# A decoder block's key projections one tile further ahead of the state products, with three key buffers, squares behind the log gates, and own and halo values drained sooner

## The chip, the cores and the metric

One Trainium2 chip, all 8 NeuronCores, one program on each. The time is the device time of the slowest core in microseconds. The cores exchange nothing: each computes 256 of the 2048 rows of the output and repeats what it needs of the rows before its own.

## What is computed

One layer on x (2048 x 1024, float32), then a final RMSNorm. Of the layer:

```python
h = rmsnorm(x, norm_gain)
q_a, k_a, v_a, z_a, q_g, k_g, v_g, z_g, r_g = split(h @ w_in)      # one projection
attn = sliding_window_attention(q_a, k_a, v_a, sinks, rel_bias) * silu(z_a)   # window 128
gk = log_sigmoid(r_g @ w_gate_up + b_gate) / 16
# gated linear attention, 4 heads, keys 64, values 128: a state carried over the whole sequence
#   state <- exp(sum gk) * state + k_to_end^T v ;  o = q_dec @ state + (causal q k^T) v
gla = rmsnorm(o, gla_norm_gain) * silu(z_g)
y = x + concat(attn, gla) @ w_out
```

## The kernel before

Each core owns two tiles of 128 rows (tiles 0 and 1) and sees up to 14 earlier tiles (2 to 15, the nearest first, zeros where there are none). It needs the state at the start of its own rows. For that it doesn't form the values of the earlier tiles: it sums M = x^T K over them (K: keys with norm and decay), 1024 x 256, in four PSUM banks (m_bank), and multiplies by the value weights once, at the end (prefix_state). Products are done in a split form: each float32 operand is written as a high part and a low part, and three matmuls (SPLIT) make one product. The high part is a ScalarE copy with rounding (split_hi, xt_part_hi), or one of VectorE (x_part_hi for even tiles); the low part is VectorE's subtraction (split_lo, xt_part_lo, x_part_lo).

**The prefix loop.** Tiles go in pairs q = 1 to 7 (tiles 2q, 2q+1). For a tile i TensorE does keys_gates(i), 24 matmuls for keys and gate ranks into a bank that keys_out(i) (ScalarE) copies to kx. square_x(i) (ScalarE) sums the squares of x, rstd_step and rank_scale (GpSimd) make the norm and the scaled ranks r_s. Then for a pair: r_transposes(q) (TensorE), ranks_hi (ScalarE), ranks_lo (VectorE), gates(q) (TensorE), log_gate(q) (ScalarE, three functions), log_sigmoid(q) and decay_scan(q) (VectorE), decay_transposes(q) (TensorE), key_decays(q) (ScalarE: two exponentials e_w), weighted_keys(q) (VectorE: product with rr and e_w, and its split kw_s), and state_product(q, s, halves) (TensorE, 24 matmuls for each tile s into m_bank). r_transposes, gates and log_sigmoid of successive pairs share one bank, g_bank, so r_transposes(n) waits for the log_sigmoid before it, and halo_keys_values, which writes there too, for all of them. The order of the pairs' gates is 1 to 6, 0, 7.

**The order is written by hand** on each engine, as one list of calls, and every engine works its list in order. TensorE in iteration q: state products of pair q-1, with r_transposes(q) and gates(q) in between; then a first part of tile 2q+4, decay_transposes(q), its rest, tile 2q+5. In the last two iterations, projections of the own tiles (kvqg0, kvqg1: attention keys, values and GLA queries) take the tiles' place in two halves each (fill). ScalarE in iteration q begins with key_decays(q-1) and has keys_out(2q+2) and keys_out(2q+3) inside, square_x(2q+2) ahead of xt_part_hi(2q+4) and ranks_hi(q). Two own tiles' squares stand at the end of iterations 3 and 5.

**The weights** come in groups of 512 columns (G_KVQG, G_V, G_Q, G_ZA, G_ZG, G_OUT0, G_OUT1), each in four pieces of 512 KB, through w_raw, which holds two pieces: a load waits until the piece two before it is split (w_lo). PIECES says which are split in which iteration; the rest follows behind the prefix. There ScalarE does own_decays_exp (from VectorE's own_decays), splits G_Q, copies M (mt_s), splits two slices of G_ZA, drains key transposes and v0 (vb), and goes on. acc is two banks used in the order of ACC_ORDER: kvqg0, kvqg1, v0, q0, q1, v1, ...; q1 (queries(1)) takes the bank that v0 leaves. kv_out(u) (VectorE) drains kvqg0 (u = 1), kvqg1 (2) and the halo's keys and values (0); all three stand between the splits of G_Q.

SP issues the loads in one list, each with its wait for a free buffer; three of the four key weight pieces are issued by ScalarE.

Of the kernel before, what the change touches and what calls it, by code (L numbers as in the profile page):

```python
# [27 lines left out]
P = 128  # L28
D = 1024
S = 2048  # L30
KT = D // P
# [112 lines left out]
def hybrid_block(nc, xt_first, xt, x, consts, up, w_kr, w_groups, final_norm_gain, out):  # L144
# [3 lines left out]
    with ExitStack() as ctx:  # L148
# [60 lines left out]
        with ExitStack() as scope:  # L209
# [14 lines left out]
            kx = s1("kx", [P, 2, 2, KR])  # L224
# [165 lines left out]
        def kr_home(i):  # L390

            return kg_own[:, i] if i < 2 else kx[:, i // 2 % 2, i % 2]
# [71 lines left out]
        LOADS = [W_EARLY[0:1], W_EARLY[1:2], [], W_EARLY[2:4]] + [W_EARLY[n:n + 1] for n in range(4, 8)]  # L464
        OWN_SQUARES = (3, 5)
        WARM_UP = 24

        def load_w_keys(eng, kt):
            n = w_piece(G_KR, kt)
            dst = w_raw[:, n, :, 0:KR] if n < 2 else x_raw[:, n - 2, 0:2 * KR].rearrange("p (k c) -> p k c", k=2)  # L470
            eng.dma_start(dst, w_kr[n]).then_inc(w_loaded[n] if n < 2 else wkr_loaded[n - 2], 16)

        with nc.Block() as block:
            @block.sync
            def _(sp):
# [22 lines left out]
                def load_w(g, kt):  # L498
                    n = w_piece(g, kt)
                    sp.wait_ge(w_lo, 2 * n - 2 if n >= 6 else split_count(G_KR, 2 * (n - 4) + 1))  # L500
                    sp.dma_start(w_raw[:, n % 2], w_groups[g - 1, kt // 2]).then_inc(w_loaded[n % 2], 16)

                sp.dma_start(const[:], consts).then_inc(const_loaded, 16)
                load_xt_halves(0)
                load_w_keys(sp, 4)
# [12 lines left out]
                for q in range(PAIRS):  # L518
                    if q in (1, 4):
                        load_x_own(q // 4)  # L520
# [201 lines left out]
            def _(act):  # L722
                load_w_keys(act, 0)
                load_w_keys(act, 2)
                load_w_keys(act, 6)
# [27 lines left out]
                def keys_out(i):  # L753

                    act.wait_ge(kr_filled, i + 1)
                    if i >= 6:
                        act.wait_ge(kw_lo, 2 * (i // 2) - 4)
                        act.wait_ge(r_ready, ranked(i - 4))
# [70 lines left out]
                log_gate(1)  # L829
                square_x(4)  # L830
                square_x(5)
# [10 lines left out]
                for q in range(2, PAIRS):  # L842
# [5 lines left out]
                    if q < PAIRS - 1:  # L848
                        square_x(2 * q + 2)
                    if 2 * q + 4 < STEPS:  # L850
                        xt_part_hi(2 * q + 4)
                    ranks_hi(q)
                    if q + 1 < PAIRS:
                        keys_out(2 * q + 2)
                    log_gate(q)
                    if q + 1 < PAIRS:
                        square_x(2 * q + 3)
                    if 2 * q + 5 < STEPS:
                        xt_part_hi(2 * q + 5)
                    x_part_hi(2 * q + 1)  # L860
                    if q + 1 < PAIRS:
                        keys_out(2 * q + 3)
# [201 lines left out]
            def _(dve):  # L1064
# [40 lines left out]
                def kv_out(u):  # L1105
# [5 lines left out]
                    else:  # L1111
                        use = f"kvqg{u - 1}"
                        wait_acc_data(dve, use)
                        src, done = acc[u - 1], acc_drained[u - 1]
# [33 lines left out]
                def weighted_keys(q):  # L1148

                    keys = kx[:, q % 2, :, 0:GKW]  # L1150
# [64 lines left out]
                xt_part_lo(7)  # L1215
                dve.wait_ge(ident_set, 6)
# [3 lines left out]
                for q in range(2, PAIRS):  # L1220
                    weighted_keys(q - 1)
                    if q == PAIRS - 1:
                        log_sigmoid(0)
                        own_scan()
                    for g, kt in PIECES[q][0:1] if q == PAIRS - 1 else PIECES[q]:
                        split_lo(dve, g, range(kt, kt + 2))
                    ranks_lo(q)
                    if 2 * q + 4 < STEPS:
                        xt_part_lo(2 * q + 4)
                    x_part_hi(2 * q)  # L1230
                    x_part_lo(2 * q)
                    log_sigmoid(q)
                    decay_scan(q)
                    if 2 * q + 5 < STEPS:
                        xt_part_lo(2 * q + 5)
# [7 lines left out]
                weighted_keys(PAIRS - 1)  # L1243
                own_decays()
# [183 lines left out]
                kv_out(1)  # L1428
                split_lo(dve, G_Q, range(2, HALF))
                kv_out(2)  # L1430
                split_lo(dve, G_Q, range(HALF, KT))
                kv_out(0)
# [70 lines left out]
            def _(pe):  # L1503
# [276 lines left out]
                def fill(q, first):  # L1780
# [169 lines left out]
```

## Time and profile before

| | before |
|---|---|
| runs, us | 235.8, 236.62, 250.11; median 236.62 |
| profiled execution | 235.09 us; span of core 3 233.3 |
| spans of the 8 cores | 227.3 to 233.3 us |
| TensorE busy | 213.8 us, 92% |
| VectorE, ScalarE, GpSimd busy | 163.4, 147.7, 66.3 us |
| mean granted clock, core 3 | 0.975 |
| moved by DMA | 37.24 MB, 160 GB/s |

The profile is of core 3, the slowest. Line numbers are those of the kernel before: L1520 keys_gates, L1533 r_transposes, L1542 gates, L1554 decay_transposes, L1569 state_product, L1590 project, L1599 halo, L1622 key_transposes, L1700 queries; L446 split_hi, L456 split_lo, L751 square_x, L759 keys_out, L839 key_decays. A timeline row is start, duration, engine, line, operation, tiles and shapes, the count where several are merged, and in brackets the idle time before and what ended it. A wait is read at the instruction that stood still; the engine that was being waited for has to be followed in its own timeline.

### The profile page before, as it was taken

Reading aid. Unit: us, or ns where it says so; the run is one execution under the profiler, and the core shown is the slowest. Engines: PE = TensorE matmul, PEld = TensorE weight load, DVE = VectorE, ACT = ScalarE, POOL = GpSimd, SP = SyncE. Lnnn points to the kernel's source line nnn. Section 1 sums busy time; section 2 is a strip of 40 time slices with the busy share of each in tenths; the row PEclk is TensorE's granted clock in tenths of the full one; section 3 lists DMA queues with packets and bytes.
Section 4 is the critical chain, followed back from the end, with each engine's and each line's share of the span. In section 5 each row is a group of like instructions: output and inputs, shape, how many; then the busy total and the mean of one; then the engine's idle time right before and its main releaser. Section 6 shows DMA issues by size and latency. Waiting matters only on the chain.

```text
span 233.3 us, 4900 instructions; the slowest of 8 cores (227.3 to 233.3 us)
## 1 busy us (share of the span) xinstructions
PE 213.8 (92%) x1452; PEld 194.7 (83%) x1452; DVE 163.4 (70%) x289; ACT 147.7 (63%) x299; POOL 66.3 (28%) x103
## 2 busy tenths in 40 slices
PE   3599988589999999998899999999999999999990
PEld 3499988589999999997879979989986776888890
DVE  4382765388997979976776866679996949746532
ACT  2465677376796869874474465567649995936421
POOL 4001514254566545953000000400001135232110
PEclk9859999979999999999999999999999999999998
DMA  5988999745766953350022369735633412394022
GB/s 61 291 259 248 313 277 300 275 105 178 229 212 232 307 150 132 96 177 1 1 90 93 111 168 194 249 101 162 188 96 90 139 44 65 117 265 190 0 90 90
DMA packets 13161, 37.24 MB, mean 160 GB/s; under 512 B 1352, under 2 KB 4304, under 8 KB 13136
## 3 DMA queue, kind: packets, MB, share of 16 engines
q1 hardware_dynamic: 12304, 35.91, 50.1%
q10 hardware_dynamic: 832, 1.03, 1.8%
q8 instruction: 12, 0.20, 0.4%
q14 instruction: 13, 0.11, 0.2%
HBM read 35.87 MB, written 1.06 MB: 158 GB/s over the span
## 4 chain that ended last, share of the span: by engine, by line
PE 73%; DMA 10%; DVE 5%; ACT 5%; issue 4%; POOLq 0%; ACTq 0%; SPq 0%; DVEq 0%
PE acc L1590 22%; PE acc L1520 14%; PE m_bank L1569 12%; DMA x_raw<-x 5%; PE acc L1700 5%; PE m_bank L1520 4%; DMA w_raw<-w_kr 3%; PE m_bank L1634 2%; PE m_bank L1617 2%; DMA w_raw<-w_groups 2%; PE m_bank L1717 2%; PE sfx L1736 2%; DVE w_slot L456 1%; PE sfx L1765 1%; PE acc L1765 1%
## 5 line engine op out<-in xcount | busy, mean ns | idle before, releaser
L1590 PE MATMUL acc<-w_slot,xt_own 128*128 128x512 f32 x192 | 47.7, 398 | 0.0
L1569 PE MATMUL m_bank<-kw_s,x_s 128*128 128x256 f32 x336 | 45.0, 290 | 0.8 <-DVE kw_s L1168 0.8
L1569 PEld LDWEIGHTS m_bank<-kw_s,x_s 128*128 128x128 f32 x336 | 42.8, 197 | 1.2 <-issue 0.9
L456 DVE SCALAR_TENSOR_TENSOR w_slot<-w_raw,const,w_slot 128x512 fp32r<-128x512 f32 x48 | 34.8, 769 | 11.5 <-ACT w_slot L446 11.5
L1590 PEld LDWEIGHTS acc<-w_slot,xt_own 128*128 128x128 f32 x192 | 35.0, 188 | 8.0 <-issue 0.8
L446 ACT ACTIVATE w_slot<-w_raw,const 128x512 fp32r<-128x512 f32 x46 | 30.3, 715 | 15.6 <-DMA w_raw<-w_groups 15.6
L1520 PE MATMUL acc<-wkr,xt_s 128*128 128x272 f32 x240 | 32.0, 290 | 0.0
L1520 PEld LDWEIGHTS acc<-wkr,xt_s 128*128 128x128 f32 x240 | 30.7, 188 | 0.0
L599 POOL TENSOR_SCALAR ms<-ss 128x1 f32<-128x1 f32 x16 | 7.1, 443 | 50.2 <-ACT junk L751 49.8
L1082 DVE TENSOR_TENSOR xt_s<-xt_raw,xt_s 128x1024 fp32r<-128x1024 f32 x13 | 15.8, 1218 | 7.3 <-ACT xt_s L733 7.2
L1102 DVE TENSOR_TENSOR x_s<-x_raw,x_s 128x1024 fp32r<-128x1024 f32 x14 | 17.2, 1225 | 1.3 <-ACT x_s L775 0.5
L751 ACT ACTIVATE junk<-x_raw 128x1024 bf16<-128x1024 f32 x14 | 14.7, 1048 | 4.7 <-DMA x_raw<-x 4.6
L1590 PE MATMUL acc<-w_slot,mix_t 128*128 128x512 f32 x72 | 17.1, 395 | 0.0
L617 POOL TENSOR_SCALAR r_s<-kx,rstd 128x48 f32<-128x48 f32 x14 | 16.0, 1146 | 2.2 <-ACT kx L759 2.1
L733 ACT ACTIVATE xt_s<-xt_raw 128x1024 fp32r<-128x1024 f32 x13 | 13.7, 1050 | 4.2 <-DMA xt_raw<-xt 4.2
L1590 PEld LDWEIGHTS acc<-w_slot,mix_t 128*128 128x128 f32 x72 | 13.5, 188 | 3.1
L602 POOL TENSOR_TENSOR rstd<-ms,neg_half 128x1 f32<-128x1 f32 x16 | 14.4, 900 | 2.7 <-POOL ms L599 0.5
L680 POOL TENSOR_SCALAR bias<-bias,const 128x1024 f32<-128x1024 f32 x1 | 2.9, 2862 | 41.4 <-DMA bias<-bias_lines 41.4
L1520 PE MATMUL acc<-wkr,xt_own 128*128 128x272 f32 x48 | 9.3, 368 | 2.9 <-DVE xt_own L1087 2.9
L1700 PE MATMUL acc<-xt_own,w_slot 128*128 128x256 f32 x96 | 11.8, 284 | 0.0
L1520 PEld LDWEIGHTS acc<-wkr,xt_own 128*128 128x128 f32 x48 | 8.7, 262 | 3.4 <-issue 3.3
L1700 PEld LDWEIGHTS acc<-xt_own,w_slot 128*128 128x128 f32 x96 | 11.6, 192 | 0.0
(196 smaller groups left out, 358.4 us busy)
## 6 DMA issues: line engine op xcount, KB each, us to landing
w_raw<-w_groups SPq DMA_DIRECT2D x28, 512.0 KB, 4.0
xt_raw<-xt SPq DMA_DIRECT2D x14, 512.0 KB, 7.0
x_raw<-x SPq DMA_DIRECT2D x14, 512.0 KB, 5.3
xt_raw<-xt_first SPq DMA_DIRECT2D x4, 256.0 KB, 9.0
x_own<-x SPq DMA_DIRECT2D x2, 512.0 KB, 8.8
bias<-bias_lines SPq DMA_DIRECT2D x1, 1024.0 KB, 9.5
y_flat<-x SPq DMA_DIRECT2D x1, 1024.0 KB, 7.7
out<-probs_t SPq DMA_DIRECT2D x2, 320.0 KB, 2.3
```

Source lines behind the costliest of these rows:

```text
L446: nc.scalar.activation(w_home(g)[:, 0, kt, :], w_raw_at(g, kt), ACT.Copy, scale=w_gain(g, kt)).then_inc(w_hi, 1)
L456: nc.vector.scalar_tensor_tensor(out=w_home(g)[:, 1, kt, :], in0=w_raw_at(g, kt), scalar=w_gain(g, kt), in1=w_home(g)[:, 0, kt, :].bitcast ...
L602: nc.gpsimd.tensor_tensor(rstd[:, cols], ms[:, cols], neg_half[:, 0:1], ALU.pow)\
L617: nc.gpsimd.tensor_scalar(r_s[:, turn(q) % 2, s, :].rearrange("p (b c) -> p b c", c=32)[:, 0:3, 0:GR], kr_home(i)[:, GKW:KR].unsqueeze(1). ...
L733: nc.scalar.activation(xt_split(i)[:, 0], xt_raw[:, i % 3], ACT.Copy).then_inc(xt_hi, 1)
L751: nc.scalar.activation(junk[:], src, ACT.Square, accum_out=ss[:, i:i + 1]).then_inc(ss_ready, 1)
L1082: nc.vector.tensor_tensor(xt_split(i)[:, 1], xt_raw[:, i % 3], xt_split(i)[:, 0].bitcast(F32), ALU.subtract).then_inc(xt_lo, 1)
L1102: nc.vector.tensor_tensor(x_s[:, i % 2, 1, :], x_raw[:, i % 4, :], x_s[:, i % 2, 0, :].bitcast(F32), ALU.subtract).then_inc(x_lo, 1)
L1520: last = nc.tensor.matmul(dst, src[:, a, kt, :], wkr[:, w, kt, :], start=(kt == 0 and n == 0), stop=(kt == KT - 1 and n == 2))
L1569: last = nc.tensor.matmul(m_bank[kt // 2][:, kt % 2 * GKW:kt % 2 * GKW + GKW], x_s[:, s, a, kt * P:(kt + 1) * P], kw_s[:, w, s, :], start= ...
L1590: last = nc.tensor.matmul(acc[b][:, :], src, w_home(g)[:, w, kt, :], start=(kt == 0 and n == 0), stop=(kt == KT - 1 and n == 2))
L1700: last = nc.tensor.matmul(acc[acc_no(use) % 2][:, c * 2 * P:(c + 1) * 2 * P], w_home(G_Q)[:, w, kt, first:first + P], xt_own[:, :, a, kt, ...
```

## The change

- kx gets a third pair buffer; keys_out(i) then waits for the pair three before.
- TensorE projects tile 8 ahead of the loop (7/8 of it ahead of decay_transposes(1)), and in iteration q tiles 2q+5 and 2q+6 in place of 2q+4 and 2q+5. The halves of kvqg0 and kvqg1 move up by one place; halo_keys_values goes ahead of decay_transposes(7), and half of v0 between that and the last state product.
- ScalarE: square_x(2q+2) goes behind log_gate(q) and xt_part_hi(2q+6), square_x(2q+3) behind keys_out(2q+5), at the end of the iteration.
- VectorE: ranks_lo(7) goes ahead of own_scan and the splits; kv_out(1) ahead of log_sigmoid(7), kv_out(2) and kv_out(0) behind weighted_keys(7), ahead of own_decays.
- Loads: all key weights from SP, the first ahead of the own tiles' halves; G_KVQG's first two pieces and x_own one or two places later.

The diff, cut to its core:

```diff
-            kx = s1("kx", [P, 2, 2, KR])
+            kx = s1("kx", [P, 3, 2, KR])
...
-        LOADS = [W_EARLY[0:1], W_EARLY[1:2], [], W_EARLY[2:4]] + [W_EARLY[n:n + 1] for n in range(4, 8)]
+        LOADS = [[], [], W_EARLY[0:2], W_EARLY[2:4]] + [W_EARLY[n:n + 1] for n in range(4, 8)]
...
                 sp.dma_start(const[:], consts).then_inc(const_loaded, 16)
+                load_w(G_KR, 0)
                 load_xt_halves(0)
-                load_w_keys(sp, 4)
+                load_w(G_KR, 2)
+                load_w(G_KR, 4)
+                load_w(G_KR, 6)
                 load_xt_halves(1)
...
-                    if q in (1, 4):
+                    if q in (2, 4):
                         load_x_own(q // 4)
...
             def _(act):
-                load_w_keys(act, 0)
-                load_w_keys(act, 2)
-                load_w_keys(act, 6)
...
                     act.wait_ge(kr_filled, i + 1)
-                    if i >= 6:
-                        act.wait_ge(kw_lo, 2 * (i // 2) - 4)
-                        act.wait_ge(r_ready, ranked(i - 4))
+                    if i >= 8:
+                        act.wait_ge(kw_lo, 2 * (i // 2) - 6)
+                        act.wait_ge(r_ready, ranked(i - 6))
...
                 log_gate(1)
+                keys_out(6)
+                xt_part_hi(8)
                 square_x(4)
+                keys_out(7)
                 square_x(5)
...
-                    if q < PAIRS - 1:
+                    if 2 * q + 5 < STEPS:
+                        xt_part_hi(2 * q + 5)
+                    ranks_hi(q)
+                    if 2 * q + 4 < STEPS:
+                        keys_out(2 * q + 4)
+                    log_gate(q)
+                    if 2 * q + 6 < STEPS:
+                        xt_part_hi(2 * q + 6)
+                    if q + 1 < PAIRS:
                         square_x(2 * q + 2)
-                    if 2 * q + 4 < STEPS:
-                        xt_part_hi(2 * q + 4)
-                    ranks_hi(q)
-                    if q + 1 < PAIRS:
-                        keys_out(2 * q + 2)
-                    log_gate(q)
+                    x_part_hi(2 * q + 1)
+                    if 2 * q + 5 < STEPS:
+                        keys_out(2 * q + 5)
                     if q + 1 < PAIRS:
                         square_x(2 * q + 3)
-                    if 2 * q + 5 < STEPS:
-                        xt_part_hi(2 * q + 5)
-                    x_part_hi(2 * q + 1)
-                    if q + 1 < PAIRS:
-                        keys_out(2 * q + 3)
                     if q in OWN_SQUARES:
...
                 xt_part_lo(7)
+                xt_part_lo(8)
...
                         log_sigmoid(0)
+                        ranks_lo(q)
                         own_scan()
                     for g, kt in PIECES[q][0:1] if q == PAIRS - 1 else PIECES[q]:
                         split_lo(dve, g, range(kt, kt + 2))
-                    ranks_lo(q)
-                    if 2 * q + 4 < STEPS:
-                        xt_part_lo(2 * q + 4)
+                    if q < PAIRS - 1:
+                        ranks_lo(q)
+                    if 2 * q + 5 < STEPS:
+                        xt_part_lo(2 * q + 5)
                     x_part_hi(2 * q)
                     x_part_lo(2 * q)
+                    if q == PAIRS - 1:
+                        kv_out(1)
                     log_sigmoid(q)
                     decay_scan(q)
-                    if 2 * q + 5 < STEPS:
-                        xt_part_lo(2 * q + 5)
+                    if 2 * q + 6 < STEPS:
+                        xt_part_lo(2 * q + 6)
...
                 weighted_keys(PAIRS - 1)
+                kv_out(2)
+                kv_out(0)
                 own_decays()
...
                 split_lo(dve, G_Q, range(2))
-                kv_out(1)
-                split_lo(dve, G_Q, range(2, HALF))
-                kv_out(2)
-                split_lo(dve, G_Q, range(HALF, KT))
-                kv_out(0)
+                split_lo(dve, G_Q, range(2, KT))
...
                 keys_gates(7)
+                keys_gates(8, early)
                 decay_transposes(1)
+                keys_gates(8, rest)
                 for q in range(2, PAIRS):
-                    if q == 2:
-                        r_transposes(q)
                     state_product(q - 1, 0, (0,))
-                    if 2 < q < PAIRS - 1:
+                    if q < PAIRS - 1:
                         r_transposes(q)
                     state_product(q - 1, 0, (1,))
-                    if q == PAIRS - 1:
+                    if q < PAIRS - 1:
+                        gates(q)
+                        state_product(q - 1, 1, (0, 1))
+                    else:
                         r_transposes(q)
                         state_product(q - 1, 1, (0,))
                         gates(q)
                         state_product(q - 1, 1, (1,))
+                    if q < PAIRS - 2:
+                        keys_gates(2 * q + 5, early)
+                        decay_transposes(q)
+                        keys_gates(2 * q + 5, rest)
+                        if 2 * q + 6 < STEPS:
+                            keys_gates(2 * q + 6)
+                        else:
+                            kvqg(0, True)
+                    elif q == PAIRS - 2:
+                        kvqg(0, False)
+                        decay_transposes(q)
+                        r_transposes(0)
+                        kvqg(1, True)
+                        gates(0)
                     else:
-                        gates(q)
-                        state_product(q - 1, 1, (0, 1))
-                    fill(q, True)
-                    decay_transposes(q)
-                    if q == PAIRS - 2:
-                        r_transposes(0)
-                    fill(q, False)
-                    if q == PAIRS - 2:
-                        gates(0)
-                    if 2 * q + 5 < STEPS:
-                        keys_gates(2 * q + 5)
-                halo_keys_values()
+                        kvqg(1, False)
+                        halo_keys_values()
+                        decay_transposes(q)
+                project("v0", G_V, 0, range(HALF))
                 for s in range(2):
                     state_product(PAIRS - 1, s, (0, 1))
 
 
-                project("v0", G_V, 0)
+                project("v0", G_V, 0, range(HALF, KT))
```

## Rows read from the trace of the kernel before

**Rows 1.** the longest waits of TensorE, core 3: total, times, longest (us)

```profile
PE g_bank L1542 <- DVE r_t L1193: 2.6, 2, 1.8
PE g_bank L1533 <- POOL r_s L617: 2.3, 1, 2.3
...
PE sfx L1554 <- DVE since L1139: 0.5, 1, 0.5
PE sfx L1622 <- DVE va L1119: 0.4, 1, 0.4
```

**Rows 2.** timeline of ScalarE, then of TensorE, ahead of SP(6); start, duration, [idle before]

```profile
108.36 0.63 ACT L839 ACTIVATE e_w<-sfx 128x256 f32<-128x256 f32 x2
...
110.70 3.10 PE L1569 MATMUL m_bank<-kw_s,x_s 128*128 128x256 f32 x24 [0.77 <-DVE kw_s L1168]
```

**Rows 3.** window: length, busy PE PEld DVE ACT POOL, granted clock, DMA, GB/s

```profile
60.00:80.00 20.00, 20.00 (x166) 19.98 (x166) 17.34 (x26) 16.60 (x29) 12.93 (x18) 1.00 0.76 232
...
48.00:51.00 3.00, 3.00 (x16) 3.00 (x15) 2.86 (x4) 2.38 (x4) 1.44 (x1) 0.50 0.42 91
```

**Rows 4.** timeline of ScalarE: 44 us; end of iteration q = 3

```profile
44.59 1.06 ACT L751 ACTIVATE junk<-x_raw 128x1024 bf16<-128x1024 f32 x1 [3.84 <-DMA x_raw<-x]
...
67.29 0.37 ACT L759 ACTIVATE kx<-acc 128x272 f32<-128x272 f32 x1
67.56 1.04 ACT L751 ACTIVATE junk<-x_own 128x1024 bf16<-128x1024 f32 x1
...
68.61 0.63 ACT L839 ACTIVATE e_w<-sfx 128x256 f32<-128x256 f32 x2
```

**Rows 5.** timeline of TensorE at tile 5

```profile
29.81 1.75 PE L1520 MATMUL m_bank<-wkr,xt_s 128*128 128x272 f32 x12 [0.69 <-DVE xt_s L1082]
```

**Rows 6.** timeline of TensorE: decT(1); tiles 8 and 9; SP(2); gates(3)

```profile
39.40 0.60 PE L1554 MATMUL sfx<-ident,since 128*128 128x128 f32 x4
...
55.28 3.63 PE L1520 MATMUL acc<-wkr,xt_s 128*128 128x272 f32 x27
58.75 1.60 PE L1569 MATMUL m_bank<-kw_s,x_s 128*128 128x256 f32 x12
...
61.84 0.41 PE L1542 MATMUL g_bank<-r_t,up_s 128*128 128x256 f32 x2
```

**Rows 7.** timeline of VectorE at the start of iteration q = 3

```profile
58.04 2.73 DVE L456 SCALAR_TENSOR_TENSOR w_slot<-w_raw,const,w_slot 128x512 fp32r<-128x512 f32 x4
61.20 0.42 DVE L1193 TENSOR_TENSOR r_t<-g_bank,r_t 32x256 fp32r<-32x256 f32 x1 [0.43 <-ACT r_t L794]
```

**Rows 8.** timeline of ScalarE (ranks_hi(7)), then of VectorE (log_sigmoid(7))

```profile
114.17 0.39 ACT L794 ACTIVATE r_t<-g_bank 128x256 fp32r<-128x256 f32 x1 [0.82 <-PE g_bank L1533]
...
119.08 0.69 DVE L1128 SCALAR_TENSOR_TENSOR ls<-g_bank,l_abs 128x512 f32<-128x512 f32 x1 [0.94 <-ACT l_abs L787]
```

**Rows 9.** busy time in windows: VectorE from own_scan through x_part_lo(14); kv_out(1)

```profile
113.10:118.10 5.00, 4.22 (x35) 4.04 (x35) 4.83 (x6) 1.79 (x4) 0.00 (x0) 1.00 0.26 87
129.60:130.70 1.10, 1.10 (x12) 1.10 (x11) 1.10 (x5) 0.40 (x1) 0.00 (x0) 1.00 0.00 0
```

**Rows 10.** timeline of TensorE, then ScalarE, then VectorE, end of the prefix

```profile
117.98 2.97 PE L1590 MATMUL acc<-w_slot,xt_own 128*128 128x512 f32 x12
121.49 0.63 PE L1554 MATMUL sfx<-ident,since 128*128 128x128 f32 x4 [0.55 <-DVE since L1139]
...
140.12 11.76 PE L1700 MATMUL acc<-xt_own,w_slot 128*128 128x256 f32 x96
...
127.45 2.55 ACT L446 ACTIVATE w_slot<-w_raw,const 128x512 fp32r<-128x512 f32 x4
...
142.34 0.69 ACT L995 ACTIVATE vb<-acc,rstd 128x512 f32<-128x512 f32 x1
...
122.28 1.41 DVE L456 SCALAR_TENSOR_TENSOR w_slot<-w_raw,const,w_slot 128x512 fp32r<-128x512 f32 x2
...
156.16 1.41 DVE L1295 SCALAR_TENSOR_TENSOR probs<-m_bank,rq,bias 128x512 f32<-128x512 f32 x2
```

More of the change, by code:

```diff
@@ L390, in kr_home @@
         def kr_home(i):
-            return kg_own[:, i] if i < 2 else kx[:, i // 2 % 2, i % 2]
+            return kg_own[:, i] if i < 2 else kx[:, i // 2 % 3, i % 2]
         def kr_bank(i):
@@ L463, in hybrid_block @@
         PIECES = [[], [], [], W_EARLY[0:2], W_EARLY[2:3], W_EARLY[3:4], W_EARLY[4:6], W_EARLY[6:8]]
-        LOADS = [W_EARLY[0:1], W_EARLY[1:2], [], W_EARLY[2:4]] + [W_EARLY[n:n + 1] for n in range(4, 8)]
+        LOADS = [[], [], W_EARLY[0:2], W_EARLY[2:4]] + [W_EARLY[n:n + 1] for n in range(4, 8)]
         OWN_SQUARES = (3, 5)
         WARM_UP = 24
[L468 to L471, printed above, removed]
         with nc.Block() as block:
@@ L499, in load_w @@
                     n = w_piece(g, kt)
+                    if g == G_KR:
+                        dst = w_raw[:, n, :, 0:KR] if n < 2 else x_raw[:, n - 2, 0:2 * KR].rearrange("p (k c) -> p k c", k=2)
+                        sp.dma_start(dst, w_kr[n]).then_inc(w_loaded[n] if n < 2 else wkr_loaded[n - 2], 16)
+                        return
                     sp.wait_ge(w_lo, 2 * n - 2 if n >= 6 else split_count(G_KR, 2 * (n - 4) + 1))
@@ L1113, in kv_out @@
                         wait_acc_data(dve, use)
+                        dve.wait_ge(rr_ready, squared(u - 1))
                         src, done = acc[u - 1], acc_drained[u - 1]
@@ L1148, in weighted_keys @@
                 def weighted_keys(q):
-                    keys = kx[:, q % 2, :, 0:GKW]
+                    keys = kx[:, q % 3, :, 0:GKW]
                     dve.wait_ge(kr_moved, 2 * q + 2)
@@ L1778, in _, with kvqg @@
                 early, rest = range(KT - 1), range(KT - 1, KT)
-                def fill(q, first):
-                    if 2 * q + 4 < STEPS:
-                        keys_gates(2 * q + 4, early if first else rest)
-                    else:
-                        t = q - (PAIRS - 2)
-                        project(f"kvqg{t}", G_KVQG, t, range(HALF) if first else range(HALF, KT))
+                def kvqg(t, first):
+                    project(f"kvqg{t}", G_KVQG, t, range(HALF) if first else range(HALF, KT))
                 keys_gates(3)
```

## The prediction

> **What bounds the kernel now.** I read the waits of TensorE first, then its timeline around each wait, then the timelines of ScalarE and VectorE at the same places. TensorE is the bound. Its waits in the loop over the preceding tiles (call it the prefix) are few: gates(2) waits 1.8 us and gates(7) 0.8 (the two of the L1542 row), r_transposes(2) waits 2.3, decay_transposes(7) 0.5, the key transposes 0.4 [rows 1]; SP(6) waits 0.8 for its weighted keys [rows 2]. (SP(q) is the state product of pair q, "decT(q)" decay_transposes(q), e_w(q) the two exponentials of key_decays(q).) Between 60 and 80 us it has no gap at all [rows 3]. The first hole has a price behind it: the granted clock reads 0.50, the 1.2 GHz level, for the 3 us from 48 [rows 3].
>
> The cause of the 1.8 us is in ScalarE's timeline: it sat 3.84 us before square_x(6), for a transfer, until 44.59, with xt_part_hi(8) and ranks_hi(2) behind it in order [rows 4]. So the change aims at real waits. The question is what its new orders make late.
>
> **The start.** The key weights move from ScalarE's queue to SP's. Today the stretch ends on a transfer: TensorE waits 0.69 us at 29.81 for tile 5, whose load has all the earlier ones in front [rows 5]. The same bytes precede tile 5 afterwards. An earlier first matmul is worth about 1 us at most if tile 5 is on time, a sparser tile 0 at half clock costs about as much; I take nothing, with 1 us either way. The Trainium skill (Trainium Kernel Development and Optimization, Key Constraints) says that transfers from all queues share the same 16 DMA engines and interleave; by it, too, the move alters which bytes come first and not how many come.
>
> **The first hole.** decT(1) starts at 39.40 [rows 6]. Afterwards 21 of tile 8's 24 matmuls go ahead of it (2.7 us, at 3.47 / 27 = 0.129 each from 55.28 to 58.75), then 3 (0.39), so TensorE is through at about 42.8. e_w(1) starts about then, as soon as decT(1) is drained, and SP follows e_w by 2.34 (108.36 to 110.70 [rows 2]): 45.15. A hole of 2.35 us is back, in place of 2.34, and with it, I assume, the half clock. What goes is the 1.84: the x loads of tile 6 now stand ahead of 1.5 MB of w and x_own, and ranks_hi(2) ahead of square_x(6).
>
> **The middle, pairs 2 to 5.** Here is the step that I think decides. Today e_w(q) is the first thing ScalarE does after decT(q), and SP follows 27 matmuls later: 55.28 to 58.75, 3.47 us [rows 6]. Afterwards ScalarE's order ends an iteration with keys_out(2q+5), square_x(2q+3), and only then key_decays(q). And keys_out(2q+5) waits for tile 2q+5, whose last 3 matmuls are behind decT(q). On the old times: matmuls done at 55.28 + 0.39, 0.26 (an estimate; bounds 0 and 0.5) for their drain and the signal, so keys_out at 55.93; 0.27 to the square, 1.05 for the square (67.29, 67.56, 68.61 [rows 4]): e_w at 57.25, SP at 59.59 by the 2.34. TensorE is there at 58.75. A wait of 0.84 us before SP(2) and SP(4). Ahead of SP(3) and SP(5) an own square of 1.05 (OWN_SQUARES 3 and 5) stands in the same place: 1.89, and for SP(5), which has 12 wide matmuls of kvqg0 before it in place of 24 of a tile, about 2.1. Sum 5.7 us. The nearest rows bound one such wait from 0 (if the signal and the chain of weighted_keys took 0.84 less) to 1.3.
>
> A second effect: weighted_keys now ends 0.3 us after SP's start instead of 0.7 before it (the splits behind it start at 58.04, SP at 58.75). At q = 3 and 6 four splits of 2.73 us follow, then ranks_lo (0.42, row at 61.20 [rows 7]), so rt_lo comes at about SP + 3.5; gates wanted it at SP + 3.09 (61.84 [rows 6]). 2 x 0.45 = 0.9 us, between 0 and 2.
>
> The moves of xt_part and of the third kx buffer I cost at nothing: tile 2q+6 is wanted some 9.6 us after SP's start and its low part is ready by about 8; without that cover each would cost its 1.2 us split. kx's third buffer only takes away a wait.
>
> **The end of the prefix.** Half of kvqg0 and then half of kvqg1 (2.8 us each) stand one place earlier, so SP(6) starts 2.9 us later in the count of work; its wait of 0.8 stays. ranks_lo(7) jumps own_scan and splits: it follows ranks_hi, which ran at SP(6) + 3.47 (114.17 [rows 8]), at SP(6) + 4.3, and gates(7)'s wait of 0.8 goes. But then own_scan, two splits and the two x steps run on VectorE before log_sigmoid(7): 4.83 us less the 0.42 of ranks_lo, and kv_out(1), 1.10 us [rows 9], before its own 0.69 [rows 8]. It ends near SP(6) + 10.7. Halo_keys_values, now ahead of decT(7), waits for just that (g_bank); TensorE reaches it at (117.98 - 110.70) - 0.78 + 2.85 = 9.35 [rows 2, 10]. Wait 1.4 us (0 to 2.5). decT(7) then has its scan, and its wait of 0.5 goes. SP(7) is covered by the half of v0.
>
> **The stream of weights after the prefix.** ScalarE splits G_Q only after own_decays_exp, and VectorE now does kv_out(2) and kv_out(0) (1.10 + 0.8 us) before own_decays. Today G_Q's split starts 5.96 us after decT(7) (121.49 to 127.45); afterwards 5.96 + 1.9 less the 0.8 us that weighted_keys(7) waited behind the splits at 122.28: 7.1 [rows 10]. From there the v0 eviction (vb) ends 15.6 us later today (142.34 + 0.69 [rows 10]), paced by loads into the two buffers of w_raw; with the second pair split sooner, 15.0. So vb is done at decT(7) + 22.1. queries(1) needs it (acc0). TensorE's own work from decT(7) to there: 0.4 + 2.8 + 5.8 + 2.8 + 0.65 + 5.8 = 18.2 (queries: half of 11.76 [rows 10]). **Wait 3.9 us.** Cover today: halo and half of kvqg1 stood behind decT(7). Then scores(0,4) needs bias_max(0,0), at 28.7 us after G_Q's split today (156.16), some 27 afterwards; TensorE has it at 27.4 and wants its first eviction 0.75 after: 0.4 us (0 to 1.7). The 0.4 us before the key transposes goes. Everything behind keeps its distance to TensorE: no row shows a wait there.
>
> **The clock.** A wait of near 4 us is longer than the 2.3 us behind which the clock reads 0.50. I add one spell: 1.75 us lost, of which about 0.5 is absorbed before scores(0,4): 1.2. [...]
>
> **Sum.** Gone: 1.84 + 0.78 + 0.5 + 0.4 = 3.6. New: 5.7 + 0.9 + 1.4 + 3.9 + 0.4 + 1.2 = 13.5. Net +9.9 on core 3's profiled execution of 235.1 us, which lies 1.5 under the median of 236.6 and 0.7 under the other quick run (235.8). From about 235.7 as the usual time: 245.5 us.
>
> **Rivals.**
> - *It does as meant (faster).* Tile 8 fills the hole, all listed waits go, with the half clock: 2.3 + 3.6 + 1.7 less a little, 228 to 230 us. Its point: e_w would have to start no later than 1.5 us after decT(q), and G_Q's split no later than 126.5. For it: the cause of the 1.8 us is really removed. Against: the order of key_decays behind the square. Chance 0.07.
> - *The middle is covered.* If weighted_keys is quicker than 2.34 or the square earlier, only the end counts: 245.5 - 5.7 - 0.9 = 239. Chance 0.14.
> - *The end is covered.* If decT(7) or the loads are quicker than counted, only the middle: 245.5 - 1.4 - 3.9 - 0.4 - 1.2 = 238.6. Chance 0.13.
> - *Half clock at each of the longer waits* (SP(3), SP(5), halo): 1.7 for two of them, 249. For it, the 2.3 us hole shows it; against, those waits are shorter. Chance 0.12.
> - My forecast, 242 to 248: 0.54.
>
> **Numbers.** Range 238 to 250. A change of 2% is about what can be told here. Faster than 231.9: 0.05. Within 2%: the two covered cases, a share of small sizes: 0.27. Slower than 241.3: 0.68.
>
> **What would show it.** In the profile after: TensorE's waits at L1569 for kw_s, some 6 to 7 us in all, the longest near 2, with e_w directly behind a square in ScalarE's timeline; a wait of the halo matmuls for ls; a wait of queries' second half for vb near 4 us. The forecast is wrong if e_w still starts within 1 us of decT, or if G_Q's split starts before 130 us.

## The result, and the profile after

| | before | after |
|---|---|---|
| median of all runs, us | 236.29 | 251.22 |
| undisturbed runs, us | 235.80 to 236.62 | 250.44 to 251.72 |
| profiled execution, us (span of its slowest core) | 235.1 (233.3, core 3) | 251.72 (249.9, core 2) |
| spans of the eight cores, us | 227.3 to 233.3 | 241.7 to 249.9 |
| TensorE busy on that core, us | 213.8 | 219.2 |

In some executions the cores of one die run at a lower clock and the time is longer; the ranges of undisturbed runs and all ratios leave these out. The ratio is 1.065 [1.061, 1.069]: slower, as forecast, but by 15 us and not by 10, and 1.2 us above the upper end of the range.

The waits of TensorE after, core 2 (total, times, longest, in us); they answer to [rows 1]:

```profile
PE m_bank L1575 <- DVE kw_s L1171: 8.8, 6, 2.3
PE m_bank L1723 <- DVE probs L1305: 4.3, 1, 4.3
...
PE acc L1706 <- DVE w_slot L456: 3.0, 2, 2.7
```

What is to be seen: the waits of gates(2), gates(7), r_transposes(2), decay_transposes(7) and the key transposes are gone. In their place six state products wait for weighted keys (L1575), the halo projection for ls, the queries for weights (L1706), and scores(0,4) (L1723), which had none on this scale before (at most 0.6 us, on core 4), is the longest of them.

TensorE's timeline at these places (start, duration, [idle before and its releaser]), core 2:

```profile
28.78 1.74 PE L1526 MATMUL m_bank<-wkr,xt_s 128*128 128x272 f32 x12 [1.80 <-DVE xt_s L1084]
...
44.37 2.90 PE L1575 MATMUL m_bank<-kw_s,x_s 128*128 128x256 f32 x12 [2.19 <-DVE kw_s L1171]
...
59.65 1.67 PE L1575 MATMUL m_bank<-kw_s,x_s 128*128 128x256 f32 x12 [0.75 <-DVE kw_s L1171]
...
74.88 2.72 PE L1575 MATMUL m_bank<-kw_s,x_s 128*128 128x256 f32 x12 [2.06 <-DVE kw_s L1171]
...
90.16 1.67 PE L1575 MATMUL m_bank<-kw_s,x_s 128*128 128x256 f32 x12 [0.89 <-DVE kw_s L1171]
...
105.16 2.37 PE L1575 MATMUL m_bank<-kw_s,x_s 128*128 128x256 f32 x12 [2.33 <-DVE kw_s L1171]
...
130.96 3.05 PE L1605 MATMUL g_bank<-w_slot,xt_halo 128*128 128x256 f32 x24 [1.56 <-DVE ls L1131]
133.85 0.60 PE L1560 MATMUL sfx<-ident,since 128*128 128x128 f32 x4
...
155.38 5.98 PE L1706 MATMUL acc<-xt_own,w_slot 128*128 128x256 f32 x48 [2.69 <-DVE w_slot L456]
...
172.34 2.04 PE L1723 MATMUL m_bank<-k2t,q2t 128*128 128x256 f32 x8 [4.32 <-DVE probs L1305]
...
181.87 0.60 PE L1623 MATMUL g_bank<-ident,probs 128*128 128x128 f32 x4
```

The first row is tile 5, the next five are SP(1) to SP(5). The short waits (0.75, 0.89) and the long ones (2.06, 2.33) alternate as forecast: the two long ones are those with an own square ahead of e_w (the 2.19 of SP(1) is the first hole). The twelve matmuls behind a short wait take 1.67 us, those behind a long one 2.4 to 2.9: the clock has fallen. The windows say so outright (columns as in [rows 3]; the granted clock is the third number from the end):

```profile
46.00:49.00 3.00, 3.00 (x20) 3.00 (x20) 0.64 (x2) 0.67 (x2) 0.00 (x0) 0.70 0.36 141
75.00:79.00 4.00, 4.00 (x22) 4.00 (x23) 1.62 (x3) 1.01 (x3) 0.01 (x1) 0.57 0.94 275
106.00:110.00 4.00, 4.00 (x24) 4.00 (x23) 2.31 (x4) 0.38 (x1) 2.08 (x2) 0.60 0.56 156
155.00:161.00 6.00, 5.62 (x47) 5.65 (x48) 3.96 (x7) 2.54 (x5) 0.00 (x0) 1.00 0.92 175
172.00:177.00 5.00, 4.66 (x22) 4.69 (x23) 4.89 (x10) 3.42 (x11) 0.00 (x0) 0.50 0.49 116
```

Behind SP(1), SP(3) and SP(5) and behind scores(0,4) part of the stretch, or all of it, runs at the 0.50 level; behind the 2.69 us wait of the queries (155 to 161) it does not. That holds for core 2. In the same execution the half rate follows SP(1), SP(3) and SP(5) on six of the eight cores each, not always the same six, and the second half of the queries on seven: all but core 2. So on core 0 (the same 48 matmuls took 5.98 us above):

```profile
154.01 7.47 PE L1706 MATMUL acc<-xt_own,w_slot 128*128 128x256 f32 x48 [2.69 <-DVE w_slot L456]
```

ScalarE's timeline shows where the middle waits come from, answering to [rows 4], core 2:

```profile
69.96 0.40 ACT L758 ACTIVATE kx<-acc 128x272 f32<-128x272 f32 x1 [1.38 <-PE acc L1526]
70.25 1.05 ACT L750 ACTIVATE junk<-x_raw 128x1024 bf16<-128x1024 f32 x1
...
71.48 1.06 ACT L750 ACTIVATE junk<-x_own 128x1024 bf16<-128x1024 f32 x1
...
72.54 0.64 ACT L841 ACTIVATE e_w<-sfx 128x256 f32<-128x256 f32 x2
```

decT(3) runs at 68.78, e_w only at 72.54; SP(3) follows e_w by 2.34 us, the distance of [rows 2].

**The account,** core 2 after against core 3 before. New waits: SP(2) to SP(5) 6.0, halo 1.6, queries 3.0, scores(0,4) 4.3. Half clock behind SP(3) and SP(5): 3.0, as from their start to that of the projection behind them it is 7.79 and 7.77 us, and 6.26 at SP(4), which ran at the full rate. Half clock behind scores(0,4): 2.5, as from 172.34 to 181.87 it is 9.53 us, and 7.07 for the same matmuls before. (The one behind SP(1) has its like in before.) Less 3.6 of old waits and 0.3 of small ones. Less 1.0 at the start: tile 5 waits 1.80 us in place of 0.69 and still starts at 28.78, where before had 29.81. That is 15.5; the spans differ by 249.9 - 233.3 = 16.6, so 1.1 us stays unexplained.

### The profile page after: what moved, and what is told of

Same layout as the page of the kernel before. It is cut to its first block, busy times and chain, and to the rows that moved or that the text cites. A ratio compares the mean times of both kernels' runs of the same rounds, so it can differ in the third digit from the quotient of the medians.

```text
span 249.9 us, 4898 instructions; the slowest of 8 cores (241.7 to 249.9 us)
## 1 busy us (share of the span) xinstructions
PE 219.2 (88%) x1452; PEld 198.9 (80%) x1452; DVE 163.6 (65%) x289; ACT 148.3 (59%) x299; POOL 55.1 (22%) x103
## 4 chain that ended last, share of the span: by engine, by line
PE 58%; DMA 13%; DVE 10%; issue 8%; ACT 6%; SPq 2%; ACTq 0%; DVEq 0%; POOLq 0%
PE acc L1596 17%; PE m_bank L1575 15%; PE acc L1526 8%; DMA xt_raw<-xt 7%; DMA w_raw<-w_groups 6%; PE m_bank L1640 3%; DVE w_slot L456 2%; PE m_bank L1623 2%; PE m_bank L1723 2%; PE sfx L1742 1%; ACT junk L750 1%; PE m_bank L1526 1%; PE sfx L1560 1%; PE g_bank L1605 1%; DVE kw_s L1171 1%
## 5 line engine op out<-in xcount | busy, mean ns | idle before, releaser
L1575 PE MATMUL m_bank<-kw_s,x_s 128*128 128x256 f32 x336 | 48.2, 302 | 8.8 <-DVE kw_s L1171 8.8
L1575 PEld LDWEIGHTS m_bank<-kw_s,x_s 128*128 128x128 f32 x336 | 45.4, 206 | 10.3 <-issue 10.2
L1526 PE MATMUL acc<-wkr,xt_s 128*128 128x272 f32 x240 | 32.6, 290 | 0.0
L1526 PEld LDWEIGHTS acc<-wkr,xt_s 128*128 128x128 f32 x240 | 30.8, 188 | 0.3 <-issue 0.2
L601 POOL TENSOR_SCALAR ms<-ss 128x1 f32<-128x1 f32 x16 | 5.4, 335 | 75.2 <-ACT junk L750 74.8
L1706 PE MATMUL acc<-xt_own,w_slot 128*128 128x256 f32 x96 | 12.2, 285 | 3.0 <-DVE w_slot L456 3.0
L1706 PEld LDWEIGHTS acc<-xt_own,w_slot 128*128 128x128 f32 x96 | 11.7, 191 | 3.4 <-issue 3.4
L604 POOL TENSOR_TENSOR rstd<-ms,neg_half 128x1 f32<-128x1 f32 x16 | 13.6, 847 | 2.7 <-POOL ms L601 0.5
L1160 DVE SCALAR_TENSOR_TENSOR kx<-kx,rr,e_w 128x256 f32<-128x256 f32 x14 | 6.2, 485 | 11.6 <-ACT e_w L841 11.6
L793 ACT ACTIVATE r_t<-g_bank 128x256 fp32r<-128x256 f32 x8 | 3.1, 384 | 15.1 <-PE g_bank L1539 15.1
L1526 PE MATMUL m_bank<-wkr,xt_s 128*128 128x272 f32 x72 | 9.7, 291 | 1.8 <-DVE xt_s L1084 1.8
```

What stands on the lines that cost most here:

```text
L604: nc.gpsimd.tensor_tensor(rstd[:, cols], ms[:, cols], neg_half[:, 0:1], ALU.pow)\
L1526: last = nc.tensor.matmul(dst, src[:, a, kt, :], wkr[:, w, kt, :], start=(kt == 0 and n == 0), stop=(kt == KT - 1 and n == 2))
L1575: last = nc.tensor.matmul(m_bank[kt // 2][:, kt % 2 * GKW:kt % 2 * GKW + GKW], x_s[:, s, a, kt * P:(kt + 1) * P], kw_s[:, w, s, :], start= ...
L1706: last = nc.tensor.matmul(acc[acc_no(use) % 2][:, c * 2 * P:(c + 1) * 2 * P], w_home(G_Q)[:, w, kt, first:first + P], xt_own[:, :, a, kt, ...
```

## The experiments

Each run stands beside runs of the kernel before on the same chip. Before read 236.3 in the session of the result, and 235.0, 235.1 and 234.3 in the three sessions below, so 251.22 is worth 1.2 to 2 us less beside these; the ratios carry the comparison.

**1. own_late:** the own squares of pairs 3 and 5 behind key_decays instead of ahead.

```diff
                     key_decays(q - 1)
+                    if q - 1 in OWN_SQUARES:
+                        square_x(OWN_SQUARES.index(q - 1))
...
                         square_x(2 * q + 3)
-                    if q in OWN_SQUARES:
-                        square_x(OWN_SQUARES.index(q))
```

> The changed kernel with one edit on ScalarE: the two own squares (iterations 3 and 5) go behind key_decays instead of ahead of it. Theory (order on ScalarE: e_w waits behind the squares, and the granted clock falls after a wait near 2 us or more): the waits for kw_s before SP(3) and SP(5) fall from 2.06 and 2.33 to about 1.0 and 1.3 us, those before SP(2) and SP(4) stay at 0.75 and 0.89, and no half clock follows SP(3) and SP(5); 2.1 us of wait and 3.5 us of half clock less, 251 to about 245.5. If the clock falls after 1 us waits too: 249. Rival (the weight stream behind the prefix sets the end, whatever the middle does): waits shrink, and the time stays near 251.

Measured 245.22, ratio 1.047 [1.037, 1.057] against 1.065: 6 us less, 4.1 by the ratios. On core 6, TensorE's waits:

```profile
PE m_bank L1575 <- DVE kw_s L1171: 6.3, 6, 2.2
PE m_bank L1723 <- DVE probs L1305: 3.7, 1, 3.7
...
PE acc L1706 <- ACT vb L997: 3.2, 1, 3.2
```

The waits of SP(3) and SP(5) fell from 2.06 and 2.33 to 0.82 and 1.09, near SP(2)'s 0.89. The two squares are 2.1 us of work; the gain is about twice that, since the half clock behind the two long waits is gone too (twelve matmuls of each now take 1.66 and 1.67 us). The last row has ACT vb where after had DVE w_slot: the queries' second half waits for both, and this run shows the eviction that the prediction named coming last.

**2. sq_ahead:** own_late, and the square of tile 2q + 3 ahead of keys_out(2q + 5).

```diff
-                    if 2 * q + 5 < STEPS:
-                        keys_out(2 * q + 5)
                     if q + 1 < PAIRS:
                         square_x(2 * q + 3)
+                    if 2 * q + 5 < STEPS:
+                        keys_out(2 * q + 5)
```

> As own_late, and square_x(2q+3) goes ahead of keys_out(2q+5), so that nothing but keys_out stands between decay_transposes and e_w. Theory: e_w starts about 1.3 us after decT in place of 2.4, the kw_s waits before SP(2) to SP(5) (6.0 us in the changed kernel) fall to 0.3 or less, with no half clock after them: 251 less 6 less 3.5, about 241.5. Rival (something else delays weighted_keys, such as VectorE's queue): the waits stay above 3 us and the time above 246. Rival (the end is set by the loads alone): 249 or more.

Measured 241.19, ratio 1.029 [1.019, 1.039]. ScalarE, then TensorE, core 2, at the same place as above:

```profile
65.05 1.04 ACT L750 ACTIVATE junk<-x_raw 128x1024 bf16<-128x1024 f32 x1
...
66.54 0.40 ACT L758 ACTIVATE kx<-acc 128x272 f32<-128x272 f32 x1 [0.35 <-PE acc L1526]
66.83 0.66 ACT L841 ACTIVATE e_w<-sfx 128x256 f32<-128x256 f32 x2
```

```profile
65.36 0.60 PE L1560 MATMUL sfx<-ident,since 128*128 128x128 f32 x4
...
69.21 1.67 PE L1575 MATMUL m_bank<-kw_s,x_s 128*128 128x256 f32 x12
```

The square runs in the time in which ScalarE waited for tile 2q + 5, e_w comes 1.5 us behind decT(3), where after had 3.8, and SP(3) has no wait (of SP(2) to SP(5) only SP(4) keeps one, 0.74). The two reorderings together take back 10 of the 15 us (8.4 by the ratios), more than the 5.7 that the prediction gave the waits of the middle: the rest is the clock, 3.0 in the account. The projections one tile ahead and the third kx buffer are still in this kernel, so this part of the loss is not theirs alone; it needs ScalarE's order.

**3. decays_early:** own_decays ahead of weighted_keys(7), kv_out(2) and kv_out(0).

```diff
+                own_decays()
                 weighted_keys(PAIRS - 1)
                 kv_out(2)
                 kv_out(0)
-                own_decays()
```

> The changed kernel with own_decays ahead of weighted_keys(7) and of kv_out(2) and kv_out(0) on VectorE. Theory (the stream of weight splits behind the prefix is started too late by VectorE's queue): the first split of G_Q starts 3.7 us sooner after decT(7), its low part about 2 us sooner; the wait in queries falls from 3.0 to about 1, the wait of scores(0,4) shrinks by up to 1 more; 251 to about 248.5. Rival (the bias transfer, behind which the third piece of G_ZA waits, decides the wait of scores(0,4) alone): the wait there grows by what queries gain, and the time moves under 1 us.

Its six executions read 248.4 and 254.3 to 256.5 us: too little for a verdict on the time. The waits in its profiled execution can be read on the first die, cores 0 to 3, whose mean granted clock (0.96 to 0.98) is about that of after (0.96 to 0.97). Core 0:

```profile
PE m_bank L1723 <- DVE probs L1305: 4.7, 1, 4.7
...
PE acc L1706 <- DVE w_slot L456: 1.3, 1, 1.3
```

Over cores 0 to 3 the queries wait 1.3, 1.4, 0 and 0.2 us, where after has 4.3, 4.2, 3.0 and 3.4; scores(0,4) waits 4.7, 3.0, 1.7 and 3.6, where after has 2.6, 1.7, 4.3 and 0. So the theory holds for the queries, and on three of the four cores the rival holds for what comes behind: much of the gain turns up again at scores(0,4). Run 5 tries the same edit on a cleaner base.

**4. before_loads:** the kernel before with nothing but the change's load order.

```diff
-        LOADS = [W_EARLY[0:1], W_EARLY[1:2], [], W_EARLY[2:4]] + ...
+        LOADS = [[], [], W_EARLY[0:2], W_EARLY[2:4]] + ...
...
-                load_w_keys(act, 0)
...
+                load_w_keys(sp, 0)
                 load_xt_halves(0)
+                load_w_keys(sp, 2)
                 load_w_keys(sp, 4)
+                load_w_keys(sp, 6)
...
-                    if q in (1, 4):
+                    if q in (2, 4):
```

> The kernel before with the change's loads alone: all key weights from SP in the new order, G_KVQG's first pieces and x_own one place later. Theory: x of tile 6 lands some 4 us sooner, ScalarE's 3.8 us wait and with it the 1.8 us wait of gates(2) on the slow cores go, and the rest stays: 236.0 to about 234. Rival (the new load order is part of the loss, by a later first tile or half clock in it): 237 or more.

Measured 233.99, ratio 0.997 [0.991, 1.003]: no harm from the loads. Core 0, TensorE's waits:

```profile
PE g_bank L1533 <- POOL r_s L620: 3.0, 1, 3.0
...
PE g_bank L1542 <- DVE r_t L1193: 1.0, 1, 1.0
```

gates(2) waits 1.0 in place of 1.84, but r_transposes(2) just ahead of it waits 3.0 in place of 2.3 [rows 1]: most of what the earlier load took from the one wait went to the other. (That is so on four of the eight cores; on the other four r_transposes(2) still waits 2.3 to 2.4.) So the 1.84 was not worth its full size by itself.

**5. end_decays:** sq_ahead, with own_decays ahead of weighted_keys(7) and the two drains behind the first low split of G_Q.

```diff
+                own_decays()
                 weighted_keys(PAIRS - 1)
-                kv_out(2)
-                kv_out(0)
-                own_decays()
...
                 split_lo(dve, G_Q, range(2))
+                kv_out(2)
+                kv_out(0)
                 split_lo(dve, G_Q, range(2, KT))
```

> sq_ahead with the start of the weight stream put right: own_decays ahead of weighted_keys(7), kv_out(2) and kv_out(0) behind the low parts of G_Q's first two slices (as before the change). Theory (the weight stream sets the time from queries on, and VectorE's queue starts it late): the first G_Q split starts about 3.5 us sooner behind decT(7), the 3.0 to 4.6 us waits in queries go, those of scores(0,4) (0 to 3.2 by core) shrink by half; 241.2 to about 236.5. Rival (the bias transfer decides at scores(0,4)): queries' wait moves there, and the time stays above 240.

Measured 237.45, ratio 1.012 [1.002, 1.021], 3.7 us below sq_ahead. ScalarE of this run, core 3, then of sq_ahead, core 2:

```profile
126.75 0.66 ACT L841 ACTIVATE e_w<-sfx 128x256 f32<-128x256 f32 x2 [5.07 <-PE sfx L1560]
...
128.77 2.68 ACT L446 ACTIVATE w_slot<-w_raw,const 128x512 fp32r<-128x512 f32 x4
```

```profile
124.72 0.66 ACT L841 ACTIVATE e_w<-sfx 128x256 f32<-128x256 f32 x2 [5.05 <-PE sfx L1560]
...
130.76 2.55 ACT L446 ACTIVATE w_slot<-w_raw,const 128x512 fp32r<-128x512 f32 x4
```

From e_w(7) to the split of G_Q it is 2.0 us in place of 6.0, and the queries' wait is gone (on core 1 0.9 us stays). So the stream of weights did hang on VectorE's order behind decT(7). The wait at scores(0,4) did not shrink by half as expected: it grew on six of the eight cores, from 0 to 3.2 us in sq_ahead to 0.8 to 3.2 here.

**6. end_full:** end_decays, with decT(7) ahead of the halo projection and kv_out(1) behind the scan of pair 7.

```diff
+                    log_sigmoid(q)
+                    decay_scan(q)
                     if q == PAIRS - 1:
                         kv_out(1)
-                    log_sigmoid(q)
-                    decay_scan(q)
...
+                        decay_transposes(q)
                         halo_keys_values()
-                        decay_transposes(q)
```

> end_decays with decay_transposes(7) ahead of halo_keys_values again, and kv_out(1) behind decay_scan(7). Theory: the 1.6 us wait of the halo for ls goes over into a wait of decT(7) for its scan of the same size, and decT(7) comes 2.5 us sooner, as the halo's 2.9 us then stand behind it: the weight stream starts 2 us sooner against TensorE's work. About 1 us faster than end_decays, 235.5. Rival (no wait on the stream is left there): the same time as end_decays.

Measured 237.31, ratio 1.012 [1.002, 1.022]: nothing gained. Core 7, TensorE's waits:

```profile
PE m_bank L1723 <- DVE probs L1303: 2.2, 1, 2.2
...
PE sfx L1560 <- DVE since L1142: 2.1, 1, 2.1
```

The halo's 1.6 us turned into 2.1 at decT(7), which needs the scan that comes behind the log-sigmoid; the halo work that stood between them had been its cover.

**7. warm:** after, with 18 transposes of the identity (results unused) ahead of SP(1), SP(3) and SP(5).

```diff
+                    if q - 1 in (1, 3, 5):
+                        pe.wait_ge(ls_ready, turn(q - 1) + 1)
+                        for _ in range(18):
+                            nc.tensor.transpose(g_bank[:, 0:P], ident[:], ident[:])
                     state_product(q - 1, 0, (0,))
```

> The changed kernel with 18 transposes of the identity into the free half of g_bank ahead of SP(1), SP(3) and SP(5), which fill most of the 2.1 to 2.3 us that TensorE waits there; nothing waits for them. Theory (a half-clock spell of 1.7 us follows each of the three waits): the same waits for weighted keys, partly filled, no granted clock of 0.5 behind them, 251.2 to about 246. Rival (the lost clock is absorbed behind, at the weight stream): under 1 us.

Measured 247.15, ratio 1.052 [1.040, 1.065]: 4.1 us below after, 2.9 by the ratios. Windows over two of the three places, core 7:

```profile
70.00:76.00 6.00, 5.87 (x51) 5.66 (x50) 3.59 (x9) 4.31 (x9) 2.62 (x8) 1.00 0.75 229
100.00:108.00 8.00, 7.61 (x64) 7.22 (x63) 6.94 (x13) 4.99 (x11) 4.52 (x7) 1.00 0.37 108
```

The clock reads 1.00 at all three places on all eight cores. The orders on ScalarE and VectorE are those of after, so the weighted keys come no sooner. This isolates the clock's share: 2.9 to 4.1 us for the three places, with a ratio whose interval overlaps that of after slightly.

**8. bias_first:** sq_ahead, with the bias transfer issued ahead of G_ZA's second piece instead of behind it.

```diff
                 load_w(G_ZA, 0)
-                load_w(G_ZA, 2)
                 sp.wait_ge(line_stored, 16)
...
                 load_bias(0, bias_loaded)
+                load_w(G_ZA, 2)
```

> sq_ahead with the 1 MB bias transfer issued ahead of G_ZA's second piece instead of behind it, some 3 us sooner. Theory (on the slowest cores the bias, and the third G_ZA piece behind it in the queue, set the wait of scores(0,4)): that wait (3.2 us on core 2) falls to 1 or less, 241.2 to about 239.5. Rival (the second piece is now late instead, and with it the eviction of q0 and v1): 241 or more.

Measured 244.58, ratio 1.040 [1.031, 1.050], 3.4 us above sq_ahead, 2.6 by the ratios, whose intervals overlap. The wait at scores(0,4) is gone, and another has come one stage earlier (waits, core 1):

```profile
PE acc L1596 <- DVE q2t L1287: 3.6, 1, 3.6
...
PE acc L1706 <- ACT vb L997: 3.6, 1, 3.6
```

Bias and weights come through one stretch of transfers; whichever is put first, the other is late. The edit moves the wait and does not shorten it, as the rival had it.

**9. loads_warm:** before_loads, with the same 18 transposes ahead of r_transposes(2). **10. full_warm:** end_full, with the fill ahead of SP(1), and on VectorE log_sigmoid(7), its scan and kv_out(1) ahead of tile 14's x steps.

> before_loads with 18 transposes of the identity into the free g_bank ahead of r_transposes(2), in the 2.3 to 3 us hole of TensorE at 40 us. Theory (the half-clock spell behind that hole costs 1.7 us, and nothing behind absorbs it): no granted clock of 0.5 in the 40s, 233.9 (233.4 where nothing disturbs) to about 232. Rival (SP(1) and gates(2) then wait for ranks, or the weight stream at scores(0,4), which has under 1 us to spare, takes it back): 233 to 234.

> end_full with the same 18 transposes ahead of SP(1), and with log_sigmoid(7) ahead of the two x steps of tile 14 on VectorE. Theory: the half clock behind SP(1) goes (1.7 us) and the 2.1 us wait of decT(7) goes over into one of about 1 us at SP(7): 237.3 to about 234.8. Rival (scores(0,4), which waits 1 to 2 us for the bias on the slow cores, takes it back): 236.5 or more.

loads_warm measured 232.56, ratio 0.990 [0.985, 0.995]: the lowest time of the study, 1% below before; its interval overlaps that of before_loads. TensorE on core 7, then before_loads on core 0:

```profile
38.69 2.13 PE L1801 MATMUL g_bank<-ident 128*128 128x128 f32 x18
41.86 0.41 PE L1533 MATMUL g_bank<-ident,r_s 128*128 128x128 f32 x2 [1.03 <-POOL r_s L620]
42.19 3.10 PE L1569 MATMUL m_bank<-kw_s,x_s 128*128 128x256 f32 x24
```

```profile
40.99 0.66 PE L1533 MATMUL g_bank<-ident,r_s 128*128 128x128 f32 x2 [3.00 <-POOL r_s L620]
41.33 4.27 PE L1569 MATMUL m_bank<-kw_s,x_s 128*128 128x256 f32 x24
```

The hole is as long (2.13 + 1.03 against 3.00), but SP(1)'s first half takes 3.10 in place of 4.27. On none of the eight cores does the clock fall there.

full_warm measured 237.35, ratio 1.013 [1.007, 1.018], the same as end_full. Its scores(0,4) on core 1:

```profile
158.75 1.38 PE L1726 MATMUL m_bank<-k2t,q2t 128*128 128x256 f32 x8 [3.15 <-DVE probs L1306]
```

TensorE arrives 3.3 us sooner than in end_full's profiled execution (155.60 against 158.88), waits 3.15 in place of 2.20, and starts 2.3 sooner. So that pair of executions shows a part of what was won in front paid back here, not all. That execution of end_full was its slowest (239.53); why the medians are equal, no run shows.

## Why the prediction was right or wrong

- **What bounds the kernel, and the direction: right.** TensorE stays the bound, and the slower time comes from the new orders of ScalarE and VectorE, shown by runs 1, 2 and 5, each of which changes orders alone.
- **The middle, 5.7 us: right** in the waits' mechanism and size: 0.75, 2.06, 0.89 and 2.33 make 6.03 (forecast 0.84, 1.89, 0.84, 2.1).
- **Gates behind the splits, 0.9: missed.** gates(3) and gates(6) show no wait. The lower bound held.
- **The first hole, 2.35: right** (2.19), with the half clock on six of the eight cores. What goes (3.6 us) did go in the change. Run 4, though, shows that the load order alone moves most of gates(2)'s wait to r_transposes(2). In after r_transposes(2) stands behind half of SP(1) and ranks_hi(2) ahead of square_x(6), and neither wait is left; the hole itself stands ahead of SP(1). Which of the new orders does it, no run tells apart.
- **Halo, 1.4: right** (1.56). My reading of it was too narrow all the same: run 6 puts decT(7) first and finds 2.1 us there. The late log-sigmoid is the cause, and both operations queue behind it.
- **Queries, 3.9: right in mechanism,** 3.0 in size. The split of G_Q starts 6.8 us behind decT(7) (forecast 7.1), and vb is evicted 14.5 us behind that (forecast 15.0). On core 2 the last low part of G_Q ends 0.1 us behind vb, so the row names w_slot; on cores 1, 4 and 7 it names vb.
- **scores(0,4), 0.4 with an upper bound of 1.7: the first failing term.** It measured 4.32 on the slowest core. I took the distance from G_Q's split to the first eviction as 27 us; it was 30.8. The bias transfer and what is queued behind it took longer than on the core that I read. From its issue (SP) to its first use (GpSimd, which waits for nothing else) it took, in after on core 2:

```profile
152.09 0.39 SPq L544 DMA_DIRECT2D bias<-bias_lines  x1
...
164.66 2.86 POOL L682 TENSOR_SCALAR bias<-bias,const 128x1024 f32<-128x1024 f32 x1 [45.66 <-DMA bias<-bias_lines]
```

  12.6 us; on core 6 it was 7.7. Over the eight cores of after it is 7.7 to 12.6 us, and the wait at scores(0,4) follows it: none on the four cores with 9.7 us or less, 1.7 to 2.6 us at 10.7 to 11.6, 4.3 at 12.6. Nor is that new. In the kernel before it was 7.5 (core 2) to 12.3 us, the 12.3 being on core 4:

```profile
136.05 0.38 SPq L542 DMA_DIRECT2D bias<-bias_lines  x1
...
148.32 2.86 POOL L680 TENSOR_SCALAR bias<-bias,const 128x1024 f32<-128x1024 f32 x1 [43.86 <-DMA bias<-bias_lines]
```

  and core 4 is the one core of before with a wait at scores(0,4), 0.6 us. I priced the stretch from core 3, where the transfer took 9.7 us. The third piece of G_ZA stands behind it in the queue, and in after ScalarE waits 6.4 us for that piece on core 2:

```profile
165.89 1.35 ACT L446 ACTIVATE w_slot<-w_raw,const 128x512 fp32r<-128x512 f32 x2 [6.37 <-DMA w_raw<-w_groups]
```

  On core 2 this piece decides, and not the bias itself: the bias is ready at 167.52, and VectorE starts the first eviction at 171.44, behind the drain of the queries and a split, which queue behind the piece.

- **The clock, 1.2: the second failing term.** It cost 5.5 on core 2. I put the one spell behind the queries. It came there on seven cores, but not on core 2, the slowest. The waits of SP(3) and SP(5), to which I gave a chance of 0.12 as a rival, brought the half clock too, and so did scores(0,4); run 7 shows the price. The rows of before had told of it, and I misread them. On core 3 the 24 matmuls behind the 2.34 us hole ran at the full rate, and the 0.50 of [rows 3] begins behind the 1.84 us wait of gates(2):

```profile
42.68 3.11 PE L1569 MATMUL m_bank<-kw_s,x_s 128*128 128x256 f32 x24
47.62 0.67 PE L1542 MATMUL g_bank<-r_t,up_s 128*128 128x256 f32 x2 [1.84 <-DVE r_t L1193]
```

  So a wait shorter than the 1.89 and 2.1 us that I forecast had the half clock behind it, and "those waits are shorter" was no argument. (On the other seven cores the same 24 matmuls took 4.36 to 4.60 us, right behind the hole.) The Trainium skill (TensorE: Matmul & The Clock Gate, Part 1) has idleness bring the half rate back. The waits of 2.06 and 2.33 us agree; the longer one of 2.69 on core 2 does not, so length alone doesn't decide here.
- **The start, 0 with 1 either way: at the edge of its bound.** Tile 5 waits 1.80 in place of 0.69, but all ahead of it is earlier, and it starts 1.0 us sooner than before.
- **The sum.** Known terms off by little: +0.3, -0.9, +0.2, -0.9. Missed: +3.9 at scores(0,4), +4.3 of clock, -1.0 at the start; small ones -0.3, and 1.1 unexplained. The net of 9.9 becomes 16.6, and 235.1 + 16.6 is the profiled 251.7. The range ended at 250 because it took in the fourth rival (249) but no second cost beside it.

Open: what decays_early is worth in time by itself; what makes the bias transfer take 8 us on one core and 12 on another, as no run varies the other cores' traffic; and the 2.2 to 3 us that end_decays, end_full and full_warm still lie above before. The wait at scores(0,4) has that size on the profiled core in all three (3.0, 2.2 and 3.2), and run 8 argues for it, but no run took the bias transfer away.

## What to carry to other kernels

On an engine that works in order, nothing but what is already due should stand between a transpose's landing and the operation that the next large group of matmuls waits for: 1 us of squares there cost 1 us of TensorE at each pair, and on most cores its clock besides. Work brought forward gains only if the transfer-paced stream behind it comes forward too; and the transfer is to be priced on its worst core, not on the slowest core's row, since the time is the maximum over cores. A hole of 2 us that can't be closed can be filled with dummy transposes that end before the real work is ready: that alone was worth 1 us or more a place.

## What the runs showed of the hardware that I had not expected

- The same wait is followed by the 1.2 GHz level on some cores and not on others. In after, waits of 2.0 to 2.3 us were, on six of eight cores each time; the queries' last wait, 2.7 to 4.1 us, was on seven and not on core 2. Behind the 2.3 to 3.0 us waits of r_transposes(2) in before_loads it was on six (0.86 mean over 38 to 50 us), and on none in loads_warm, where 2.13 us of transposes filled most of them.
- The same 1 MB bias transfer took 7.5 to 12.3 us over the eight cores of one execution of before, and 7.7 to 12.6 in after: the spread between cores is larger than the whole effect of most of the edits.
